# Tiles of branch A's gate beside the last attention head, with SiLU by tanh

### What does this kernel compute?

```python
h = rms_norm(x, norm_g[l])
proj = jnp.einsum('bsd,dc->bsc', h, w_in[l])
q, k, v, z_a, u, vb, z_b, g_a, g_b = jnp.split(proj, split_idx, axis=-1)
...
o = diff_attention(qh, kh, vh, lam, slopes)
o = rms_norm(o, subln_g[l], SUBLN_EPS) * (1.0 - lam_init)
y_a = o.reshape(B, S, WIDTH_A) * jax.nn.silu(z_a)
y_b = spatial_gating(jax.nn.gelu(u), jax.nn.gelu(vb), ln_b_g[l], ln_b_b[l],
                     w_s[l], b_s[l]) * jax.nn.silu(z_b)
merged = (jax.nn.sigmoid(g_a) * jnp.einsum('bsc,cd->bsd', y_a, w_a[l])
          + jax.nn.sigmoid(g_b) * jnp.einsum('bsc,cd->bsd', y_b, w_b[l]))
x = x + jnp.einsum('bsd,de->bse', merged, w_out[l])
...
return rms_norm(x, final_g)
```

### What was edited?

The last head's 38 steps get four quanta each, up to 144, for 18 of the 32 tiles of z_a. Each tile is 8 matmuls into bank 7; ScalarE takes tanh(z/2) of it into a float32 buffer, one of two, and VectorE writes (tanh + 1) * z, which is twice SiLU(z), over it into YA; the factor 0.5 goes into the sub-norm's scale. A tile's matmuls wait until VectorE has emptied the one before. The other 14 tiles of z_a, done the same way, go through the eight banks at the head of the run behind the steps, and v_b follows them. YA changes places with Z and lies over the first K, Q, V set, which the last head doesn't use. The last head's K, Q and V are projected in another order, those from the other core's blocks first, and the first four weight halves are loaded during the head before the last, once 8 of these units are done. The remaining changed lines (left out) only give the small buffers tA and tB their new place.

```diff
@@ -39,6 +39,11 @@
 SPAN = {128: 127, 256: 383, 512: 895}
 NQUANTA = 8 * NPROJ
 
+NZ = 18
+ZSTEP = 4
+
+LAST_UNITS = [4, 5, 6, 7] + list(range(16, 20)) + list(range(4)) + list(range(8, 16))
+
 
 def head_steps(h):
 
@@ -88,7 +93,7 @@
 
     steps = head_steps(HEADS[p])
     if p + 1 == NH:
-        return [0] * len(steps)
+        return [min(8 * NZ, ZSTEP * n) for n in range(len(steps))]
     pe = [0.67 * (s[4] - s[3]) / 512 for s in steps]
     act = [sum(0.18 + 0.00167 * (b - a) for a, b, _ in segments(HEADS[p], s)) for s in steps]
     want = [act[min(n + 1, len(steps) - 1)] - pe[n] for n in range(len(steps))]
@@ -135,8 +140,8 @@
 def psum_uses():
 
     order, filled = [0, 1, 2, 3, 7, 4, 5, 6], [0] * 8
-    units = [("vb", hf, s) for hf in range(2) for s in range(NOWN)]
-    units += [("za",) + x for x in tiles()]
+    units = [("za",) + x for x in tiles()[NZ:]]
+    units += [("vb", hf, s) for hf in range(2) for s in range(NOWN)]
     for n, x in enumerate(tiles()):
         units.append(("u",) + x)
         if n % 2:
@@ -250,11 +255,13 @@
 
             WB = [sbuf(es2, "wh%d" % i, [128, 8, 512], BF16) for i in range(NWB)]
 
+            YA = sbuf(es2, "YA", [128, 8, NOWN * 128], BF16)
             Z = sbuf(es2, "Z", [128, NOWN, D], BF16)
-            YA = sbuf(es2, "YA", [128, 8, NOWN * 128], BF16)
             YB = sbuf(es2, "YB", [128, 8, NOWN * 128], BF16)
-            tA = [sbuf(es2, "tA%d" % i, [128, 512], BF16) for i in range(2)]
-            tB = [sbuf(es2, "tB%d" % i, [128, 512], BF16) for i in range(2)]
+
+            tT = sbuf(es2, "tT", [128, 2, 512], F32)
+        tA = [tT[:, 0, :].bitcast(BF16)[:, i * 512:(i + 1) * 512] for i in range(2)]
+        tB = [tT[:, 1, :].bitcast(BF16)[:, i * 512:(i + 1) * 512] for i in range(2)]
         MT = Z[:].rearrange("p s d -> p (s d)").rearrange("p (c t) -> p c t", c=8)
 
         xr = [o_n[:].rearrange("p s d -> p (s d)").bitcast(F32)[:, i * D:(i + 1) * D] for i in range(8)]
@@ -305,6 +312,9 @@
         s_rw = semaphore("s_rw")
         s_c3 = semaphore("s_c3")
         s_vbs = semaphore("s_vbs")
+        s_za = semaphore("s_za")
+        s_zt = semaphore("s_zt")
+        s_ze = semaphore("s_ze")
         s_on = semaphore("s_on")
         s_vn = semaphore("s_vn")
         s_unit = semaphore("s_unit")
@@ -336,14 +346,14 @@
                     LAST_IN[4 * p + G, ob] = n
         USE = psum_uses()
 
-        WSRC = [(w_in_d, C_VB), (w_in_d, C_VB + 512), (w_in_d, C_ZA), (w_in_d, C_ZA + 512),
+        WSRC = [(w_in_d, C_ZA), (w_in_d, C_ZA + 512), (w_in_d, C_VB), (w_in_d, C_VB + 512),
                 (w_in_d, C_U), (w_in_d, C_U + 512), (w_in_d, C_ZB), (w_in_d, C_ZB + 512),
                 (w_a_d, 0), (w_in_d, C_GA), (w_a_d, 512), (w_in_d, C_GA + 512),
                 (w_b_d, 0), (w_in_d, C_GB), (w_b_d, 512), (w_in_d, C_GB + 512),
                 (w_out_d, 0), (w_out_d, 512)]
 
-        LAST_OF = [("vb", hf, NOWN - 1) for hf in range(2)]
-        LAST_OF += [(job, half, 3, 3) for job in ("za", "u", "zb") for half in range(2)]
+        LAST_OF = [("za", half, 3, 3) for half in range(2)] + [("vb", hf, NOWN - 1) for hf in range(2)]
+        LAST_OF += [(job, half, 3, 3) for job in ("u", "zb") for half in range(2)]
         LAST_OF += [("g", br, half, 3, 3) for br in range(2) for half in range(2)]
         JOB_OF = [0, 1, 2, 3, 4, 5, 6, 7, 8, 8, 9, 9, 10, 10, 11, 11, 12, 12]
 
@@ -357,6 +367,8 @@
 
         FIRST_UNITS = first_units()
 
+        ZLOAD = min(n for n in range(FIRST[NH - 2], FIRST[NH - 1]) if DONE[n] >= 64)
+
         def evicted(p, u):
 
             return NPROJ // 2 + NPROJ * (p - 1) + u + 1
@@ -370,6 +382,13 @@
 
             b, used = USE[key]
             eng.wait_ge(s_empty[b], used + 1)
+
+        def za_used(eng, k):
+
+            if k < NZ:
+                eng.wait_ge(s_ze, k + 1)
+            else:
+                emptied(eng, ("za",) + tiles()[k])
 
         def gate_read(eng, a):
 
@@ -460,10 +479,10 @@
 
                     e.wait_ge(s_proj, NPROJ * p)
                     pair_weights(p // 2 + 1)
-                if p == NH - 1 and step_weights < 8:
+                if n > ZLOAD and step_weights < 8:
 
                     if step_weights == 0:
-                        e.wait_ge(s_proj, NPROJ * NH)
+                        e.wait_ge(s_proj, NPROJ * (NH - 1) + 8)
                     gate_weights(step_weights // 2, step_weights % 2)
                     step_weights += 1
                 if i_d >= 0 and not which:
@@ -472,7 +491,10 @@
                     e.tensor_tensor(out=blk, in0=blk, in1=trim[:, :].unsqueeze(1).to_broadcast([128, 2, 128]),
                                     op=ALU.mult).then_inc(s_mask, 1)
             for n in range(NWB, len(WSRC)):
-                full(e, LAST_OF[JOB_OF[n - NWB]])
+                if n == NWB:
+                    e.wait_ge(s_za, 16)
+                else:
+                    full(e, LAST_OF[JOB_OF[n - NWB]])
                 for ch in range(2):
                     gate_weights(n, ch)
 
@@ -504,6 +526,8 @@
                             ht_done(e, t + NOWN * (4 <= u < 8 or u >= 16))
                 elif q == 0:
                     e.wait_ge(s_pev, evicted(p, u) - 1)
+                if p == NH - 1:
+                    u = LAST_UNITS[u]
                 w0 = HEADS[p] % 2 * 128
                 wi = p // 2 % 2
                 if q == 0 and p % 2 == 0 and u in (0, 8, 12):
@@ -524,6 +548,23 @@
                 if q == 7:
                     mm.then_inc(s_proj, 1)
 
+            def za_quantum(k):
+
+                i, dc = divmod(k, 8)
+                half, tg, c4 = tiles()[i]
+                if dc == 0:
+                    if i == 0:
+                        e.wait_ge(s_pev, evicted(NH - 1, NPROJ - 1))
+                        e.wait_ge(s_wh[0], 32)
+                    else:
+                        e.wait_ge(s_ze, i)
+                    if i == 16:
+                        e.wait_ge(s_wh[1], 32)
+                mm = e.matmul(bank(7), lhsT=WB[half][:, dc, c4 * 128:(c4 + 1) * 128],
+                              rhs=hT_own[:, dc, tg * 512:(tg + 1) * 512], start=(dc == 0), stop=(dc == 7))
+                if dc == 7:
+                    mm.then_inc(s_za, 1)
+
             def qk(n):
                 p, (G, j, which, c0, c1, i_d) = STEPS[n]
                 bi = NOWN * which + j
@@ -531,7 +572,7 @@
                     e.wait_ge(s_pev, NPROJ // 2)
                     e.wait_ge(s_pea, NPROJ // 2)
                 elif n == FIRST[p]:
-                    e.wait_ge(s_pev, evicted(p, 11))
+                    e.wait_ge(s_pev, evicted(p, 15 if p == NH - 1 else 11))
                 if n >= 2:
                     e.wait_ge(s_exp, n - 1)
                 for m in range(2):
@@ -602,7 +643,10 @@
                 if late:
                     pv(n)
                 for k in quanta:
-                    quantum(p + 1, k)
+                    if p + 1 < NH:
+                        quantum(p + 1, k)
+                    else:
+                        za_quantum(k)
                 if not late:
                     pv(n)
 
@@ -613,6 +657,8 @@
                     e.wait_ge(s_empty[b], used)
                 elif 4 <= b < 7:
                     e.wait_ge(s_oc[b - 4], 4 * NH)
+                elif b == 7:
+                    e.wait_ge(s_ze, NZ)
                 return b
 
             def channel_major(key, wt, srcT, c4, tg):
@@ -623,19 +669,16 @@
                 mm.then_inc(s_full[b], 1)
 
             e.wait_ge(s_exp, NSTEPS)
-            e.wait_ge(s_pev, evicted(NH - 1, NPROJ - 1))
+            for half, tg, c4 in tiles()[NZ:]:
+                channel_major(("za", half, tg, c4), WB[half], hT_own, c4, tg)
             for hf in range(2):
-                e.wait_ge(s_wh[hf], 32)
+                e.wait_ge(s_wh[2 + hf], 32)
                 for s in range(NOWN):
                     b = ready(("vb", hf, s))
                     for dc in range(8):
-                        mm = e.matmul(bank(b), lhsT=hT_own[:, dc, s * 128:(s + 1) * 128], rhs=WB[hf][:, dc, :],
+                        mm = e.matmul(bank(b), lhsT=hT_own[:, dc, s * 128:(s + 1) * 128], rhs=WB[2 + hf][:, dc, :],
                                       start=(dc == 0), stop=(dc == 7))
                     mm.then_inc(s_full[b], 1)
-            for half, tg, c4 in tiles():
-                if tg == 0 and c4 == 0:
-                    e.wait_ge(s_wh[2 + half], 32)
-                channel_major(("za", half, tg, c4), WB[2 + half], hT_own, c4, tg)
             for n, (half, tg, c4) in enumerate(tiles()):
                 if tg == 0 and c4 == 0:
                     e.wait_ge(s_wh[half], 64)
@@ -742,6 +785,18 @@
 
             e.wait_ge(s_lamp, 2)
             e.activation(out=lamw[:, 2:4], in_=lamw[:, 0:2], func=AF.Exp).then_inc(s_lame, 1)
+            def za_tanh(k):
+
+                if k < NZ:
+                    b = 7
+                    e.wait_ge(s_za, k + 1)
+                else:
+                    b, used = USE[("za",) + tiles()[k]]
```

(66 more changed lines are left out.)

### Where does the old version spend its time?

The page is one execution under the profiler, slowest core; times in us unless marked ns, Lnnn a source line. Parts: engine busy times, 40 slices in busy tenths (PEclk is TensorE's granted clock), DMA queues, the critical chain, the costliest instruction groups (busy, mean ns, idle before and its releaser), DMA issues.

```text
span 1339.1 us, 27350 instructions; the slowest of 8 cores (1332.6 to 1339.1 us)
## 1 busy us (share of the span) xinstructions
PE 1233.5 (92%) x9886; PEld 682.9 (51%) x9886; DVE 565.4 (42%) x1041; ACT 712.5 (53%) x1131; POOL 132.3 (10%) x184
## 2 busy tenths in 40 slices
PE   1687999999999999999898979999999999999997
PEld 1454566566566456456464644444555444444443
DVE  3583223323422422533435467840347521233367
ACT  4585777777777777667565564433333211111143
POOL 1001001002001101101011151000000001101000
PEclk9798999999999999999999967999999999999999
DMA  9854000002100000400000072224235204175024
GB/s 214 248 150 49 1 2 2 1 2 27 23 1 2 1 1 2 49 1 2 1 2 1 2 92 36 32 32 57 38 81 110 48 1 63 50 140 63 1 80 173
DMA packets 64193, 63.05 MB, mean 47 GB/s; under 512 B 2880, under 2 KB 53440, under 8 KB 64064
## 3 DMA queue, kind: packets, MB, share of 16 engines
q0 software_dynamic: 49920, 25.17, 15.6%
q1 hardware_dynamic: 14144, 36.12, 8.5%
HBM read 78.06 MB, written 8.39 MB: 65 GB/s over the span
## 4 chain that ended last, share of the span: by engine, by line
PE 81%; ACT 6%; issue 4%; DVE 4%; DMA 4%; POOL 1%; ACTq 0%; DVEq 0%; POOLq 0%
PE psall L621 29%; PE psall L555 13%; PE psall L516 12%; PE psall L522 9%; PE psall L539 9%; ACT sb_P L753 5%; PE psall L632 4%; PE psall L683 4%; DMA sb_wV<-w_in 4%; POOL sb_P L472 1%; DVE sb_KT L858 1%; PE psall L648 1%; PE psall L658 1%; PE psall L488 0%; ACT sb_junk L695 0%
## 5 line engine op out<-in xcount | busy, mean ns | idle before, releaser
L753 ACT ACTIVATE sb_P<-psall,sb_bias 128x256 bf16<-128x256 f32 (+3 forms) x696 | 498.9, 749 | 209.8 <-PE psall L539 206.1
L555 PE MATMUL psall<-sb_V,sb_P 128*128 128x130 bf16 x3192 | 278.8, 223 | 40.5 <-ACT sb_P L753 21.9
L621 PE MATMUL psall<-sb_hT_own,sb_wh 128*128 128x512 bf16 x1280 | 294.5, 379 | 0.0
L555 PEld LDWEIGHTS psall<-sb_V,sb_P 128*128 128x128 bf16 x3192 | 207.9, 98 | 125.2 <-issue 84.0
L621 PEld LDWEIGHTS psall<-sb_hT_own,sb_wh 128*128 128x128 bf16 x1280 | 123.3, 98 | 139.9
L539 PE MATMUL psall<-sb_QT,sb_KT 64*128 64x512 bf16 (+3 forms) x1060 | 181.9, 341 | 0.0
L780 ACT ACTIVATE sb_tA<-psall 128x512 bf16<-128x512 f32 x96 | 57.3, 597 | 219.4 <-PE psall L621 219.3
L472 POOL TENSOR_TENSOR sb_P<-sb_P,sb_trim 128x256 bf16<-128x256 bf16 x128 | 89.0, 696 | 608.5 <-ACT sb_P L753 608.4
L861 DVE CAST sb_V<-psall 128x512 bf16<-128x512 f32 x58 | 40.1, 692 | 161.9 <-PE psall L522 161.9
L539 PEld LDWEIGHTS psall<-sb_QT,sb_KT 64*128 64x128 bf16 x1060 | 50.8, 93 | 88.7 <-issue 47.5
L858 DVE CAST sb_KT<-psall 128x512 bf16<-128x512 f32 x62 | 42.8, 690 | 110.0 <-PE psall L516 110.0
(11 more groups left out here) (119 smaller groups left out, 1009.1 us busy)
## 6 DMA issues: line engine op xcount, KB each, us to landing
sb_xt<-x SPq DMA_DIRECT2D x32, 512.0 KB, 15.8
sb_wh<-w_in POOLq DMA_DIRECT2D x24, 512.0 KB, 11.5
sb_o_n<-x SPq DMA_DIRECT2D x8, 512.0 KB, 10.3
sb_YA<-x SPq DMA_DIRECT2D x8, 512.0 KB, 11.0
out<-sb_o_n SPq DMA_DIRECT2D x16, 256.0 KB, 2.1
out<-sb_YA SPq DMA_DIRECT2D x16, 256.0 KB, 2.2
sb_wK<-w_in POOLq DMA_DIRECT2D x4, 512.0 KB, 11.1
sb_wQ<-w_in POOLq DMA_DIRECT2D x4, 512.0 KB, 13.2
```

What stands on the lines that cost most here:

```text
L555: mm = e.matmul(reg, lhsT=P[n % NP][:, m, i * 128:(i + 1) * 128], rhs=V[p % 2][:, NOWN * which + j, :], start=first, stop=False, skip_grou ...
L621: mm = e.matmul(bank(b), lhsT=wt[:, dc, c4 * 128:(c4 + 1) * 128], rhs=srcT[:, dc, tg * 512:(tg + 1) * 512], start=(dc == 0), stop=(dc == 7))
L753: ex = e.activation(out=P[n % NP][:, :, a:b], in_=S[:, :, a:b], func=AF.Exp, scale=0.125, bias=bias[:, col:col + 1])
```

### How fast was the old version?

| | us |
|---|---|
| median of 3 runs | 1342.26 |
| lowest, highest | 1339.61, 1343.51 |
| the profiled execution's own time | 1340.3 |
| its span, slowest core | 1339.1 |
| busy: TensorE | 1233.5 (92%) |
| busy: ScalarE | 712.5 (53%) |
| busy: VectorE | 565.4 (42%) |
| busy: GpSimd | 132.3 (10%) |
| chain that ended last, by engine | TensorE 81%, ScalarE 6%, issue 4%, VectorE 4%, DMA 4%, GpSimd 1% |

### Did it help?

New time over old: 1.0031, so close to no change.

The changed kernel is a little slower: its undisturbed runs take 1.0031 times as long as those of the kernel before, with a 95% interval of 1.0019 to 1.0042, which is 4.2 us (2.5 to 5.6). The medians of all ten runs of each are 1347.41 and 1342.0 us; the ratio leaves out runs in which one die ran at a lower clock, four of the ten after the change, and so it is the figure to go by.

What follows compares the result with a forecast made beforehand. The prediction took a dense TensorE run behind the last head to set the end: that run's loss less the head's gain. -31.5 - 2 + 28.5 + 1.5 = -3.5 us, put at -5, gave 1337 us, range 1325 to 1360.

Steps and rivals of the forecast that it cites:

- What is removed behind the head: Run behind the last head: 18 tiles, 144 matmuls fewer, 31.5 us; starting at the full clock saves 2 us more.
- The ring through the one bank: Last head: after a tile's last matmul, exponential, tanh, multiply and handovers take 1.7 us; TensorE fills only about 0.6.
- The size of the head: Last head: steps' TensorE work falls from 31 to 16 us; 3.6 us a tile, 67 us in all, 28.5 more.
- The normalisation of Z in front of the first evictions: Before the first transposed tiles' evictions: work once hidden beside z_a's tiles now stands in front, costing perhaps 1.5 us.
- The way to slower that was named: Last head: TensorE only 0.7 busy, clock stays at or falls to 0.50; head 102 us, kernel 1370; slower 0.26.
- The prediction's sum: Whole kernel: -31.5 - 2 + 28.5 + 1.5 = -3.5 us, then put at -5; faster 0.52.
- the three terms: Savings behind the head (31.5 and 2 us), growth of the last head (28.5), Z's normalisation before the evictions (1.5).

### Why was the prediction wrong?

The prediction said 1337 us, 5 us faster; the kernel became 4.2 us slower. There are two causes. The 18 tiles cost beside the last head about what they saved behind it, because each waited for the one bank that they share: the head grew by 32.1 us, and the run of z_a and v_b behind it shrank by 33.7. And what turned this near-draw into a loss is a new stall of TensorE at the transposed blocks of the attention output, where VectorE's normalisation of Z now stands in the way: 5.2 us. With that stall taken away alone the kernel took 0.9989 of the time before, in place of 1.0031.

- **What is removed behind the head: right.** Expected were 31.5 us of matmuls and 2 us from a start at the full clock, 33.5 together. Measured were 33.7; the first 256 matmuls of v_b take 55.3 us in place of 57.9.

- **The ring through the one bank: right as a mechanism.** The prediction had the end of a tile's matmuls, ScalarE's tanh, VectorE's multiply and the next tile's first matmul in one line, with about 1.1 us of TensorE's idle time in each. Measured were 17 waits of 1.06 us. With the bank freed by tanh alone, and the same number of passes on every engine, the head fell from 71.0 to 56.8 us and the kernel to 0.9929 of the time before. With 12 tiles and each third step left free, only 4 of the 11 handovers of the bank were waited for, 2.4 us in all, and the kernel took 0.9964. The waiting is what ate the gain of the overlap.

- **The size of the head: too small, the first of two steps that failed.** The prediction halved the steps' own 31 us of TensorE at the half clock to 16 at the full one, and so came to 2.6 us of work a tile, 3.6 with the wait, and a head of 67 us. Measured were 3.81 us a tile and 71.0 us. Taking off the 18.7 us of waits, 52.3 us are left, of which 144 matmuls at 0.217 us are 31.2; so the steps took 21 us, not 16. The halving was wrong: the busy time of the steps' narrow matmuls fell from 32.4 to 22.8 us, to 0.70, and a pair of them went from 0.32 or 0.34 us to 0.22 or 0.21. Why a pair does not halve with the clock is not shown. The wait had its right size: from a tile's last matmul to the next tile's first the forecast 1.7 us held (1.68 in the ring from 807.49 to 809.17 us). In the sum this step is worth 3.6 us, the head's growth of 32.1 in place of 28.5.

- **The normalisation of Z in front of the first evictions: named, but 3.7 us too small, the second failed step.** The prediction gave it 1.5 us. VectorE took 13.8 us from v_b's last statistics to the end of its 16 passes over Z before it emptied the first bank of transposed output; TensorE stood for 3.44 us, and in the half clock that followed eight matmuls took 3.47 us in place of 1.73. With two evictions put ahead of the passes, the stretch from the first to the last transposed block came back from 64.1 to 58.9 us and the kernel to 0.9989 of the time before. The prediction had counted the stall short and left out the clock behind it.

- **The way to slower that was named did not come.** That was a clock at 0.50 through the head. It was 1.00 in all of it, with TensorE busy for 0.69 to 0.79.

- **Not seen: the early weight loads.** GpSimd no longer issues eight transfers (0.92 us each) between the head's first masks. In the changed kernel without tiles in the head, the head took 36.6 us instead of 38.9, and TensorE's waits for the masks were 3.1 us instead of 5.7. Against that shorter head the 18 tiles cost 34.4 us, 1.91 a tile, and save 1.85: slightly dearer than where they came from.

- **The arithmetic of the whole.** The prediction's sum was -3.5, shaded to -5 on the ground that the stall was more likely over- than underrated; that ground had no row behind it. With the three terms at their measured size the sum is -33.7 + 32.1 + 5.2 = +3.6, which lies within the measured +2.5 to +5.6. Two terms of some thirty microseconds nearly cancel, and an error of a tenth in one of them, with the stall, decided the sign: either error alone would have left the sum at about 0. The other 0.8 us, in the heads before the last one, go with a short fall of the clock there, on 7 of the 8 cores after and 3 of the 8 before. With the two evictions put first, a kernel that is the same up to there, it was 4 of 8, so this is not shown to belong to the change.

### What carries over to other kernels?

Work put into the gaps of a stage costs there its own time plus what its buffer's ring adds; with one PSUM bank write down that ring (last matmul, each reader, the handovers), and start a tile only as often as other work covers it. Fewer tiles (12 in 38 steps instead of 18) brought more than all that fit (0.9964 of the time before instead of 1.0031), since a tile in the head cost 1.20 us instead of 1.91. And work measured at the half clock is not to be halved for the full one without a row for matmuls of its own width: here it fell to 0.70. Whenever a stage is moved away, look for the engine whose serial work it was hiding: here 13.8 us of VectorE's, which became harmless when two evictions were put ahead of its 16 passes.

### What was not expected of the hardware?

- A stall of 3.44 us on TensorE was followed by a stretch at a granted clock of 0.50, which cost another 1.74 us, half as much as the stall itself.
- TensorE kept a granted clock of 1.00 for 70 us (all eight cores did) while it was busy for only 0.69 to 0.79 of them, in pieces with idle times of about 1 us between them; with the narrow steps alone, busy for about 0.80 to 0.89 of each 10 us at 0.50, it stayed at 0.50. Such a stage is not safe all the same: with 12 tiles in the head one core of eight fell to a mean of 0.83 from 790 to 800 us, and between 700 and 740 us, in the head before the last, 3 of 8 cores before the change and 7 of 8 after it fell to a mean of 0.96.
- Narrow matmuls in pairs did not take twice as long at the half clock: 32.4 us of busy time at 0.50 were 22.8 at 1.00.
- The eight transfers cost GpSimd 0.92 us each just to issue, and TensorE waited for the masks behind them: 5.7 us in the head with them, 3.1 in one without.
